# Experts' sum kept with tokens on partitions over the raw residual, norm and last gate moved into VectorE's copies, last block written out behind the loop

### Which function is being tuned?

```python
x_lat = x_lat + m_l[2] * (mix_l @ w_out[i])
h_l = _modulate(_rmsnorm(x_lat, norm_ffn_g[i]), m_l[3], m_l[4])      # gain g2, shift
f_l = moe_ffn(h_l, router_w, router_b, w_gu, b_gu, w_dn, b_dn)
x_lat = x_lat + m_l[5] * f_l                                          # last gate g5
return _rmsnorm(x_lat, final_g)

def moe_ffn(h, ...):
    logits = h @ router_w + router_b
    top_logit, top_idx = lax.top_k(logits, TOP_K)       # 4 of 32
    gates = jax.nn.softmax(top_logit, axis=-1)
    ...                                                  # tokens of each expert in blocks of at most 64
    gu = xb @ w_gu[e] + b_gu[e]                          # 1024 -> 1024 (gate, up interleaved)
    gate, up = minimum(gu[:, 0::2], 7), clip(gu[:, 1::2], -7, 7)
    act = (up + 1.0) * gate * sigmoid(1.702 * gate)
    y = act @ w_dn[e] + b_dn[e]                          # 512 -> 1024
    # the sum over the four experts of a token, each y times its gate
```

### What does the change do?

- `facc` now has the tokens on its partitions. Its first content is the residual itself: TensorE turns `xT` with the plain identity (before: with the diagonal matrices of g2 that ScalarE made), and leaves the accumulation open. ScalarE's copies of it, `h2TM`, are thus without g2.
- g2 and the last gate g5 are spread over all partitions by small matmuls (`g2r` ahead of the router's `lg`; g5 in the first block), and VectorE multiplies them in where ScalarE had only copied: `gathered` and `gated_out`.
- `scatter(a)` adds 512 columns for one half of the tokens, by two matmuls; before, eight matmuls had 256 columns each. The bias of the down projection is multiplied by g5 once and is added in the last block.
- The last block stands behind the loop, without the gather, selection and turns for a next one; its gates are spread before its down projection. The final norm reads `facc` where it lies, and its root is taken for each half by itself.

```diff
@@ -181,12 +181,12 @@
        ("cB", "dve"), ("ar5", "act")]
-    + [("lgs", "act"), ("lg", "dve"), ("at5", "dve"), ("pos", "dve"), ("cnt", "dve"), ("start", "dve"), ("pgT", "dve"), ("it0", "dve"),
+    + [("lgs", "act"), ("g2r", "act"), ("lg", "dve"), ("at5", "dve"), ("pos", "dve"), ("cnt", "dve"), ("start", "dve"), ("pgT", "dve"), ("it0", "dve"),
        ("ids", "dve")]
...
-BANK_OF = {"at5": 3, "pos": 0, "cnt": 1, "pgT": 2, "start": 0, "it0": 2, "ids": 2}
+BANK_OF = {"g2r": 0, "lg": 3, "at5": 3, "pos": 0, "cnt": 1, "pgT": 2, "start": 0, "it0": 2, "ids": 2}
@@ -437,7 +437,7 @@
         lgs = proj[:, 256:512]
-        diag = small[:, 0:1024].rearrange("p (k n) -> p k n", k=KT)
+        g2row, g5row = proj[:, 768:1280], proj[:, 1280:1792]
@@ -461,7 +461,7 @@
         GT = small[:, 3328:3584]
-        facc = psum[:, 4:8, :].rearrange("p b (o t) -> p (b o) t", o=2)
+        facc = psum[:, 4:8, :].rearrange("p (a h) n -> p a h n", a=2)
         at3 = [0]
@@ -489,7 +489,7 @@
         Ecol = epart(CAP)
-        nb = epart(6)
+        nb = epart(7)
         Jm = epart(NE)
@@ -691,8 +691,9 @@
-            pool.wait_ge(S("last_ssq"), 2)
-            power(tiny[:, 52:54], tiny[:, 50:52], 1.0 / D, 2).then_inc(S("last_root"), 1)
+            for a in range(2):
+                pool.wait_ge(S("last_ssq"), a + 1)
+                power(tiny[:, 52 + a:53 + a], tiny[:, 50 + a:51 + a], 1.0 / D, 1).then_inc(S("last_root"), 1)
@@ -915,10 +916,6 @@
                                                    ACT.Sigmoid), "glu", "act")
-            act.wait_ge(S("g2_ready"), 1)
-            for k in range(KT):
-                ins = nc.scalar.activation(diag[:, k, :], ident, ACT.Identity, scale=g2[:, k:k + 1])
-            ins.then_inc(S("diag_ready"), 1)
             copy_out("ar5", ada_sb[5], bank("ar5")[:, 0:256])
@@ -932,6 +929,8 @@
             copy_out("lgs", lgs, bank("lgs")[:, 0:NLAT])
+            act.wait_ge(S("s5_done"), 1)
+            copy_out("g2r", g2row, bank("g2r"))
             warm(ACT.Exp)
@@ -943,39 +942,31 @@
-            def gathered(n):
-                act.wait_ge(S("hgt_full"), n)
-                nc.scalar.copy(hgTM, psum[:, 3, :]).then_inc(S("hgt_ready"), 1)
...
                 nc.scalar.activation(es, eg, ACT.Sigmoid, scale=ALPHA).then_inc(S("sig_ready"), 1)
-                gathered(n + 1)
...
                 nc.scalar.copy(aT.rearrange("p i h c -> p (i h c)"), psum[:, 2, :]).then_inc(S("aT_ready"), 1)
-                act.wait_ge(S("d_full"), n)
-                act.wait_ge(S("sc_full"), n + 1)
-                nc.scalar.copy(ey, psum[:, 3, :]).then_inc(S("y_ready"), 1)
-            gathered(1)
...
             act.wait_ge(S("ids_ready"), 1)
-            n_items = act.value_load(ids[0:1, NI:NI + 1], min_val=NE, max_val=NI - 3)
-            with act.Fori(2, n_items) as it:
+            last = act.value_load(ids[0:1, NI:NI + 1], min_val=NE - 1, max_val=NI - 4)
+            with act.Fori(2, last) as it:
                 gated(it + 1)
                 down(it + 1)
+            gated(last + 1)
+            down(last + 1)
             for a in range(2):
                 act.wait_ge(S("fin_full"), a + 1)
-                nc.scalar.activation(h2TM[:, a, :].rearrange("p (b n) -> p b n", b=2), psum[:, 2 * a:2 * a + 2, :],
+                nc.scalar.activation(h2TM[:, a, :].rearrange("p (b n) -> p b n", b=2), facc[:, a, :, :],
                                      ACT.Square, accum_out=tiny[:, 50 + a:51 + a]).then_inc(S("last_ssq"), 1)
@@ -1554,6 +1545,17 @@
+            def gathered(n):
+                dve.wait_ge(S("hgt_full"), n)
+                mul(hgTM, psum[:, 3, :], g2row).then_inc(S("hgt_ready"), 1)
+            def gated_out(n):
+                dve.wait_ge(S("d_full"), n)
+                dve.wait_ge(S("sc_full"), n + 1)
+                mul(ey, psum[:, 3, :], g5row).then_inc(S("y_ready"), 1)
@@ -1579,6 +1581,9 @@
             link(add(nb[w3, 5:6], nb[w3, 0:1], con("own", 3 * NE)[:, 0:1]))
+            link(sub(nb[w3, 6:7], nb[w3, 5:6], con("first", 3 * NE)))
+            ring.wait_emptied(dve, "g2r")
+            gathered(1)
             ring.wait_filled(dve, "start")
@@ -1607,35 +1612,47 @@
             swiglu(1)
+            gathered(2)
             ring.wait_filled(dve, "ids")
...
-            def block_of(it):
+            dve.wait_ge(S("bias_in"), 48)
+            dve.wait_ge(S("rows_cleared"), 1)
+            dve.wait_ge(S("g5_full"), 1)
+            w64 = slice(2 * NE, 3 * NE)
+            mul(bdn[w64, 0:512], bdn[w64, 0:512], psum[w64, 0, :])
+            v.tensor_copy(g5row, psum[:, 1, :]).then_inc(S("g5_copied"), 1)
+            dve.wait_ge(S("g5_copied"), 1)
+            mul(bdn[w64, 512:1024], bdn[w64, 512:1024], g5row[w64, :]).then_inc(S("bdn_ready"), 1)
+            def block_of(it, more=True):
+                gated_out(it)
                 gates(it + 1, it + 1)
-                dve.wait_ge(S("hgt_full"), it + 1)
-                select(it + 3)
+                if more:
+                    dve.wait_ge(S("hgt_full"), it + 1)
+                    select(it + 3)
                 swiglu(it + 1)
+                if more:
+                    gathered(it + 2)
                 expert(it + 2)
-                turned(it + 2)
+                if more:
+                    turned(it + 2)
             block_of(1)
-            n_items = dve.value_load(ids[0:1, NI:NI + 1], min_val=NE, max_val=NI - 3)
-            with dve.Fori(2, n_items) as it:
+            last = dve.value_load(ids[0:1, NI:NI + 1], min_val=NE - 1, max_val=NI - 4)
+            with dve.Fori(2, last) as it:
                 block_of(it)
-            gates(n_items + 1, n_items + 1)
-            dve.wait_ge(S("sc_full"), n_items + 2)
-            for k in range(KT):
-                v.scalar_tensor_tensor(xT[:, k, :], facc[:, k, :], mod[:, 40 + k, 0:1], xT[:, k, :], ALU.mult,
-                                       ALU.add).then_inc(S("x3_ready"), 1)
-            dve.wait_ge(S("last_root"), 1)
+            block_of(last, False)
+            gates(last + 2, last + 2)
+            gated_out(last + 1)
...
             for a in range(2):
-                v.scalar_tensor_tensor(h2TM[:, a, :].rearrange("p (b n) -> p b n", b=2), psum[:, 2 * a:2 * a + 2, :],
+                dve.wait_ge(S("last_root"), a + 1)
+                v.scalar_tensor_tensor(h2TM[:, a, :].rearrange("p (b n) -> p b n", b=2), facc[:, a, :, :],
                                        tiny[:, 52 + a:53 + a], gfin.rearrange("p (b n) -> p b n", b=2),
@@ -2069,24 +2086,30 @@
             ring.mark_filled(logits(3))
+            pe.wait_ge(S("g2_ready"), 1)
+            b = start("g2r")
+            for k in range(KT):
+                ins = mm(b[64 * (k // 4):64 * (k // 4) + 64, P * (k % 4):P * (k % 4 + 1)],
+                         g2[:, k:k + 1].to_broadcast([P, 64]), ident, start=True, stop=True, skip_group_check=True)
+            ring.mark_filled(ins)
             ring.wait_emptied(pe, "lgs")
...
             ring.mark_filled(ins)
-            pe.wait_ge(S("diag_ready"), 1)
             for a in range(2):
                 for k in range(KT):
-                    ins = mm(psum[:, 4 + 2 * a + k // 4, P * (k % 4):P * (k % 4 + 1)], xT[:, k, P * a:P * (a + 1)],
-                             diag[:, k, :], start=True, stop=True)
+                    ins = mm(facc[:, a, k // 4, P * (k % 4):P * (k % 4 + 1)], xT[:, k, P * a:P * (a + 1)], ident,
+                             start=(k % 4 == 0), stop=False, skip_group_check=True)
             ins.then_inc(S("z_full"), 1)
...
-            def down_bias(k0, k1):
-                for k in range(k0, k1):
-                    mm(facc[:, k, :], bdn[:, P * k:P * (k + 1)], gatT, start=(k % 2 == 0), stop=False,
-                       skip_group_check=True)
+            def down_bias():
+                for a in range(2):
+                    for h in range(2):
+                        mm(facc[:, a, h, :], gatT[:, P * a:P * (a + 1)], bdn[:, 512 * h:512 * (h + 1)], start=False,
+                           stop=False, skip_group_check=True)
@@ -2132,12 +2155,11 @@
-            def scatter(k0, k1):
-                for k in range(k0, k1):
-                    for h, q in enumerate(halves):
-                        ins = mm(facc[:, 4 * h + k, :], ey[q, P * k:P * (k + 1)], GT[q, :], start=False, stop=False,
-                                 skip_group_check=True)
+            def scatter(a):
+                for h, q in enumerate(halves):
+                    ins = mm(facc[:, a, h, :], GT[q, P * a:P * (a + 1)], ey[q, :], start=False, stop=False,
+                             skip_group_check=True)
                 return ins
@@ -2213,21 +2235,28 @@
             mm(b[0:1, 0:NI], nb[ne, 3:4], Em[ne, :], start=True, stop=True)
-            for at_, col in ((AT_ITEMS, nb[ne, 5:6]), (AT_ACTIVE, nb[ne, 1:2])):
+            for at_, col in ((AT_ITEMS, nb[ne, 6:7]), (AT_ACTIVE, nb[ne, 1:2])):
```

(59 more changed lines are left out.)

### What does the profiler show before the change?

One profiled execution on the slowest core, in us unless ns is written; L12 is line 12 of the kernel. 1 busy time (PEld: TensorE's weight loads), 2 busy tenths in 40 slices (PEclk: granted clock), 3 DMA queues, 4 the chain that ended last, 5 costly groups with the idle time before them and its releaser, 6 DMA issues.

```text
span 1223.3 us, 16406 instructions
## 1 busy us (share of the span) xinstructions
PE 1143.0 (93%) x6573; PEld 499.8 (41%) x6574; DVE 349.9 (29%) x787; ACT 162.2 (13%) x281; POOL 44.8 (4%) x78
## 2 busy tenths in 40 slices
PE   4999989989999999999999999999999999999996
PEld 2467867844334333333333333333333333333333
DVE  1799978341112112111111112111111111111113
ACT  3233423120001000000000001000000000000001
POOL 1224020000000000000000000000000000000000
PEclk9899999999999999999999999999999999999998
DMA  9838695969899999999999599999999999999992
GB/s 366 243 90 114 208 344 199 391 240 368 338 430 429 428 429 429 429 428 428 428 429 428 225 432 429 429 429 429 429 428 429 429 429 428 428 428 428 429 429 109
DMA packets 52494, 452.87 MB, mean 370 GB/s; under 512 B 9316, under 2 KB 18066, under 8 KB 27762
## 3 DMA queue, kind: packets, MB, share of 16 engines
q1 hardware_dynamic: 47712, 445.78, 88.2%
q0 software_dynamic: 2512, 4.97, 2.4%
q10 hardware_dynamic: 2242, 1.73, 0.4%
HBM read 450.13 MB, written 2.33 MB: 370 GB/s over the span
## 4 chain that ended last, share of the span: by engine, by line
PE 47%; DMA 44%; DVE 5%; SPq 1%; issue 1%; ACT 1%; POOL 0%; DVEq 0%; POOLq 0%; ACTq 0%
DMA arena<-in_exp_w_gu_dram 41%; PE psum L2150 21%; PE psum L2170 7%; PE psum L1717 6%; PE psum L1653 2%; PE psum L2026 2%; DMA arena<-in_ada_w_dram 2%; PE psum L2139 1%; PE psum L1809 1%; PE psum L2126 1%; SPq L563 1%; DVE small L1566 1%; DVE small L1569 1%; DVE small L1562 1%; PE psum L1678 1%
## 5 line engine op out<-in xcount | busy, mean ns | idle before, releaser
L2150 PE MATMUL psum<-arena,small 128*64 128x512 f32 x2080 | 462.2, 596 | 33.9 <-DMA arena<-in_exp_w_gu_dram 33.9
L2150 PEld LDWEIGHTS psum<-arena,small 128*64 128x64 f32 x2080 | 143.0, 137 | 349.8 <-issue 277.2
L2170 PE MATMUL psum<-arena,small 128*64 128x512 f32 x1056 | 233.9, 595 | 0.8 <-ACT small L960 0.8
L1562 DVE TENSOR_SCALAR small<-psum 128x512 f32<-128x512 f32 x33 | 22.8, 692 | 445.9 <-PE psum L2150 445.9
L2170 PEld LDWEIGHTS psum<-arena,small 128*64 128x64 f32 x1056 | 73.3, 137 | 143.1 <-issue 142.1
L1545 DVE TENSOR_SCALAR small<-psum,ext 128x256 f32<-128x256 f32 x33 | 16.0, 484 | 283.1 <-PE psum L2132 283.1
L954 ACT ACTIVATE small<-small 128x512 f32<-128x512 f32 x33 | 20.8, 630 | 541.5 <-DVE small L1562 541.5
L1717 PE MATMUL psum<-features,arena 128*128 128x256 f32 (+1 forms) x240 | 77.6, 483 | 0.0
L2139 PE MATMUL psum<-small 64*128 64x256 f32 x528 | 75.5, 406 | 1.3 <-DVE small L1010 1.3
L2110 PE MATMUL psum<-features,ext 128*64 128x512 f32 x272 | 65.6, 604 | 1.3 <-DVE ext L1575 1.3
L2139 PEld LDWEIGHTS psum<-small 64*128 64x128 f32 x528 | 46.2, 187 | 34.9 <-issue 28.1
(11 more groups left out here) (359 smaller groups left out, 790.0 us busy)
## 6 DMA issues: line engine op xcount, KB each, us to landing
arena<-in_exp_w_gu_dram SPq DMA_DIRECT2D x126, 2048.0 KB, 23.4
arena<-in_exp_w_dn_dram SPq DMA_DIRECT2D x64, 2048.0 KB, 21.7
arena<-in_ada_w_dram SPq DMA_DIRECT2D x24, 1024.0 KB, 10.2
arena<-in_w_in_dram SPq DMA_DIRECT2D x8, 1024.0 KB, 11.0
arena<-s_lags POOLq DMA_DIRECT2D x16, 128.0 KB, 9.4
arena<-in_w_out_dram SPq DMA_DIRECT2D x2, 1024.0 KB, 8.0
const<-in_exp_w_gu_dram SPq DMA_DIRECT2D x1, 2048.0 KB, 11.4
features<-in_exp_w_gu_dram SPq DMA_DIRECT2D x1, 2048.0 KB, 11.8
```

Of the source, the lines that this page charges most:

```text
L1562: v.tensor_scalar(eg2, gu[:, :, :, 0], LIMIT, None, ALU.min).then_inc(S("gclip_ready"), 1)
L2150: ins = mm(psum[q, b_, :], hg[:, c % 4, c // 4, :], slot(c)[:, at_:at_ + 512] if w is None else w[:, at_:at_ + 512], start=False, stop=(c ...
L2170: ins = mm(psum[q, 3, :], aT[:, j % 4, j // 4, :], slot(8 + c)[:, 1024 * a + 512 * h:1024 * a + 512 * (h + 1)], start=(j == 0), stop=(j == ...
```

### How fast was the old version?

| | |
|---|---|
| time, median of 3 | 1223.16 us (1222.23 to 1228.92) |
| the profiled execution's own time | 1225.12 us |
| its span | 1223.3 us |
| granted TensorE clock, mean | 0.99 |
| PE busy | 1143.0 us (93%) |
| PE weight loads busy | 499.8 us (41%) |
| DVE busy | 349.9 us (29%) |
| ACT busy | 162.2 us (13%) |
| POOL busy | 44.8 us (4%) |
| HBM | 370 GB/s over the span, 428 to 430 GB/s in most slices of the expert loop |
| chain that ended last | PE 47%, DMA 44%, DVE 5% |
| `gate_up` matmuls, PE psum L2150 | 462.2 us busy, 2080 records |
| `down` matmuls, PE psum L2170 | 233.9 us busy, 1056 records |

### Faster or slower?

The kernel needs nearly the same time, 0.31% less.

The changed kernel takes 1222.12 us (median of 14 runs, 1218.20 to 1223.35) against 1225.59 us for the kernel before, timed beside it (14 runs, 1220.81 to 1229.24). The ratio is 0.9969, with a 95% interval of 0.9954 to 0.9983: 0.31% faster, about 3.8 us (the medians are 3.5 us apart). The forecast was 1218.4 us, in a range of 1215.0 to 1222.5, most likely within 0.5%.

The account below looks back on a forecast made before the run. Weight transfers were taken to bound the steady loop, leaving head, repeated-expert block and tail to count: +1.6 - 0.2 - 6.2 = -4.8 us, giving 1218.4 us, between 1215.0 and 1222.5.

Parts of the forecast that it names:

- +1.6 us in the head: Start up to the transfers' restart: g2 matmuls, gathered copy and later first down cost 2.0 us, two scatters return 0.2 each.
- -0.2 in the repeated expert's block: The TensorE-bound block at 680 us, 27.1 us long, was to take 0.2 us less.
- -6.2 in the tail: From the last gate-up's end at 1193.03 us to the kernel's end: near 1217.1 us instead of 1223.3.
- The loop gives nothing: Steady blocks: transfers bound them at about 29.4 us against 27.1 for TensorE, so work saved inside is hidden.
- The feared case: VectorE's copies stretch blocks from 27.1 to 29.9 us; some 31 blocks lose 0.5 each, 1234 us; slower had chance 0.05.
- The cheaper scatter: Scatter with as many columns, half the weight loads: 0.2 us less a block, last one 1.7 us instead of 2.94.
- Ahead of the down's end: Tail from last gate-up through down bias 3.4, scatter 1.7 and down 7.0 us: ends at 1207.5, 2.3 us later.
- Behind the down's end: Tail's rest from 1207.5 to near 1217.1 us: gates, residual pass with its transposes and unsplit root are gone.
- spreading g2 ahead of the router: Head: 16 matmul records take 2.0 us, 0.4 hidden under ScalarE's copy, so the router chain starts 1.6 us later.
- the first gathered copy: Head, now on VectorE: adds 0.1 us.
- the first down: Head: starts another 0.3 us later; 3.7 us of bias go, 24 broadcast records (3.0 us) come, transposes wait for VectorE.
- The clock in the head: First gather in the head: at full clock instead of its 3.37 us it would give 1.5 us more.

### Why was the prediction right in its time, and wrong in some of its terms?

The change made the kernel 3.8 us faster (ratio 0.9969, interval 0.9954 to 0.9983), because the tail behind the last gate-up fell from 30.24 us to 25.02 and 24.98 us in its two profiles. Timed once more beside other runs of the kernel before, it gave 0.9987 (0.9973 to 1.0001), 1.6 us, which is not clear of noise by itself. The forecast was 4.8 us less, 1218.4 us in a range up to 1222.5; the median was 1222.12 us, near the upper end, beside a kernel before that ran 2.4 us slower in those runs than the 1223.16 us from which the forecast started. The way and the rough size of the total held. The sum of +1.6 us in the head, -0.2 in the repeated expert's block and -6.2 in the tail held in its signs, save that of the block, not in its pieces.

**The loop gives nothing, right.** The forecast said that the weight transfers hide what TensorE saves or spends in a steady block. A block bound by transfers took 29.36 us before and after, although one bound by TensorE went from 27.06 to 27.18 us. With two matmuls more in each block, 0.86 us longer where TensorE bounds, the transfer-bound blocks stayed at 29.36, and 30 blocks together took 853.5 us in place of 852.7 and 852.8, where 26 us had been added. The feared case, VectorE's gathered and gated copies stretching a block beyond the transfers, would have needed 2.3 us more a block; it got 0.12.

**The cheaper scatter, wrong.** Forecast: half as many weight loads make the scatter 0.2 us cheaper in a block and bring the last one from 2.94 to 1.7 us. On the chain of waits the half scatter takes 1.06 us in both forms, eight records with 256 columns or four with 512: the columns are as many, and half the weight loads changed nothing. The 2.94 us of the last one before were the low clock: 16 records of the old form took 2.00 us once the gates had been put ahead of the down, with the granted clock at 1.00 in place of 0.50 to 0.58, and the new form's last scatter takes 1.99. So the repeated expert's block did not return 0.2 us, it costs 0.12 more (27.06 to 27.18 us; the two kernels with the old sum have 27.06, all with the new one 27.18 or, with the two matmuls more, 28.04). The term of the sum was a row taken at 1.2 GHz and read as work.

**The tail, right in its cause, 1.0 us too large.** Forecast -6.2, measured -5.2. Ahead of the down's end it lost 2.9 us and not 2.3: 3.63 us of down bias for 3.4, and 1.92 us of scatter for 1.7. Behind the down's end it went from 18.1 us to 10.0, where 8.5 us had been forecast to go. What made it is the form of the sum. With the last block put back into the loop and the bias added earlier, the tail was 23.64 us, 6.6 us under that of before: the pass that adds the residual, the sixteen transposes behind it, and the root that waited for both halves are gone. With only the last block written out, and the old sum, the tail fell by 2.5 us, of which 1.2 come from the gates that no longer stand behind the down and 1.3 are the clock, and the kernel was not measurably faster (ratio 0.9998, interval 0.9979 to 1.0018).

That 1.3 us of clock stands in the tail of the kernel before (30.24 us, 28.9 without it), and there is one profile of it. With it taken out, the pieces close: -5.3 for the form of the sum, -1.2 for the last block written out, +2.6 for the bias that now stands ahead of the last down, together -3.9 us. That the forecast's -6.2 came as near as -5.2 is in part luck: it took 1.2 us off the last scatter for its weight loads, and the profile shows about as much for another reason, a clock that was low in one execution and not in the other.

**The head, right in its sign, smaller than forecast.** Up to the second gate-up the forecast was +2.0 us (1.6 for spreading g2 ahead of the router, 0.1 for the first gathered copy, 0.3 for the first down); the scatters behind it were to return 0.4. From the end of the logits to the second gate-up the kernel before took 59.74 us. With the clock low in the same place, the first gather (3.37 and 3.38 us for 1.94), the changed kernel took 60.52: +0.8. Two terms were too large, for one reason. The 16 records that spread g2 put the router 1.0 us back, not 1.6: they took 1.5 us and not 2.0. The 24 that spread the last gate took 2.4 us and not 3.0 in place of 3.7 us of down bias, so that the step from the first to the second gate-up went from 29.55 us to 29.21, where 0.3 more had been forecast. Both have weights 32 or 64 columns wide, and the forecast had gone by records with 128 columns (0.12 us each). The 0.4 us of the scatters did not come, as above.

The clock in the head was an afterthought of the forecast, and it moves single executions by more than its terms were wrong. The change took away 3.7 us of down bias that had filled TensorE's wait for VectorE, and left a wait of 1.58 us there for the copy of the ids, behind the gathered copy that is now VectorE's. In three of five profiles with this order the matmuls that spread the last gate, behind that wait, took 3.9 us for 2.3; in one the first gather was slow; in one neither was. Over the head those four are alike (60.5 to 60.7 us, two of them with an added 3.63 or 0.86 us taken off), and the fifth, the changed kernel's first profile, had 59.08. Moved into the wait, the spreading matmuls ran at the full clock, and the kernel took 1219.23 us beside 1222.50 for the changed one.

The Trainium skill, "TensorE: Matmul & The Clock Gate", Part 1, says of this gate that "the default state is throttled, and activity releases the throttle". The traces agree in that the low stretches (0.50 to 0.58) follow TensorE's waits, and 1.00 comes back while it works, as in the down projection that began at 0.50 and ended at 0.98. Behind waits of the same length the clock also stayed at 1.00 in other executions.

**A cost that the forecast did not have.** The piece between the second and the last gate-up was 1.4 to 1.5 us longer in both profiles of the changed kernel, of which 0.8 to 0.9 us lie in the last gate-up's transfer, 26.3 to 26.4 us in place of 25.5. In all five profiles that have this, the trace shows a packet of the instruction queue, 0.02 MB, at 1174 to 1182 us, while the last weights are on their way; in the three without it, that packet comes behind the weights (1204 and 1208 us) or not at all. One of those three has the last block written out too. That a fetch of code delays the transfer fits this, but no run moved the packet alone. Nor is the packet all: 0.5 us more lie between the repeated expert's block and the last but one, of which 0.12 are that block itself, and 0.1 ahead of it. With the new form of the sum alone, and no packet there, the middle was still 0.9 us longer than before. What makes the rest is open.

With the head at +0.8, the middle at +1.4 and the tail at -5.2 the traces give -3.0 us, inside the measured interval (-2.1 to -5.6 us); with the kernel before at the full clock in its tail they give -1.7, which fits only the second measurement. How often the kernel before has that low stretch is not known. The single profiled execution gave -7.0, because it had 2.6 us less ahead of all that was changed, and no low stretch in the head.

### What carries over to other kernels?

Price a change at the ends of a transfer-bound loop, not inside it: there, what the last result still has to pass through (residual pass, transposes, a joint root) stands open, and a form of the sum that leaves the result where it is used is worth more than the order of the last block.

Before a matmul's row goes into a sum, look at the granted clock of its stretch, and at the shape of its weights. And before TensorE's work is taken out of a place where it waits anyway, allow for the clock behind the wait: without the 3.6 us of bias in the last block, 1.7 of the 2.6 us won were lost to the clock in the profiled execution, though three of the eight times (1216.83 to 1218.92 us, the others 1221.67 and more) look as if they had kept them.

Compare traces piece by piece from a point that the change cannot reach, and compare pieces whose clock is the same. Two executions of one kernel here differed by 5.3 us ahead of anything that was changed.

### What was not expected of the hardware?

- TensorE's granted clock fell to 0.50 behind waits of 1.2 to 1.7 us in all, but not each time. The first gather, behind 1.17 us, took 1.94 us in five profiles of six with g2 spread ahead of it and 3.38 in the sixth; without g2, behind 1.26 us, 3.37 and 3.45. Behind waits of 0.93 and 0.75 us the last down took 8.78 us, behind 0.92 and 0.75 us in another kernel 7.09. Behind 1.25 us the last scatter ran at 0.58 in one kernel and at 1.00 in another. No profile of the eight had more than one low stretch between 250 us and the second gate-up.
- Four scatter records of 64x512 take 1.06 us on the chain, and so do eight of 64x256.
- Records with 128 columns took 0.12 us each with weights 128 columns wide (32 in 3.82 us) and 0.10 us with weights 64 columns wide (16 in 1.58 us).
- With 428 to 430 GB/s on the way, one instruction packet of 0.02 MB goes with 0.8 to 0.9 us more for a transfer of 2 MB.
